# Stick-breaking attention layer: scores issued one slot ahead, a weight part behind the last block's product, lower parts first on VectorE

### Which function is being tuned?

```python
def sb_mixer(h, w_in, w_out):                      # h: RMS-normed x, 1024 x 1024
    q, k, v, gate = jnp.split(h @ w_in, 4, axis=-1)   # 16 heads of 64
    o = stick_breaking_attention(heads(q), heads(k), heads(v))
    return (o * jax.nn.silu(gate)) @ w_out

# one query block of 128 against all keys before it
z = jnp.einsum('bhqd,bhkd->bhqk', qb, kf) * scale
log_beta = jax.nn.log_sigmoid(z)
log_1m = jnp.where(mask, log_beta - z, 0.0)
after = lax.cumsum(log_1m, axis=3, reverse=True) - log_1m
a = jnp.where(mask, jnp.exp(log_beta + after), 0.0)
out = jnp.einsum('bhqk,bhkd->bhqd', a, vf)
...
x = x + y; return rmsnorm(x, final_g)
```

### Which lines change?

TensorE's slot now begins with the transposes of v and the projection part; the scores of the next block (in slot 15, of the next pair's block 0) come behind them and ahead of the products with v. Before, a slot began with its own block's scores, slots 0 and 8 with two blocks. VectorE takes the lower parts of `aT` first in a slot, then the sum into oT, then the lower parts of k and q and the gate product. GpSimd makes the weight parts in slots 1, 3, 5, 7, ... instead of 1, 2, 5, 6, ...

```diff
             def slot(p, par, s):                      # TensorE
-                q_late = is_first(p) and s == 0
-                if q_late:
-                    project_part(p, s)
-                if not is_tail(p):
-
-                    for block in {0: (s, s + 1), 1: ()}.get(s % 8, (s,)):
-                        scores(p, par, block)
                 if v_t_at(p, s) is not None:
...
-                if not is_tail(p) and s in proj_slots(p) and not q_late:
+                if not is_tail(p) and s in proj_slots(p):
                     project_part(p, s)
                 if isinstance(p, int):
                     for _ in range(EARLY_BY_SLOT.get((p, s), 0)):
                         project_out(*early.pop(0))
+
+                if is_first(p) and s == 0:
+                    scores(p, par, s)
+                if s < SLOTS - 1 and not is_tail(p):
+                    scores(p, par, s + 1)
+                elif not is_last(p) and not is_tail(p):
+                    scores(p + 1, 1 - par, 0)
 
                 for t, av, ahh, grp, j in av_at(p, s):
...
             def slot(p, par, s):                      # VectorE
-                evac = evac_at(p, s)
-                if evac:
-                    ...  (heads_lo of k, q)
-                if gate_at(p, s):
-                    ...  (gate product, L982)
-                if s % 4 == 1 and av_at(p, s - 1) and (not is_tail(p) or s < 9):
-                    ...  (sum into oT, L990)
                 for t, av, _, grp, j in (units_at(p, s - 1) if s else av_at(p, 0)):
                     ...  (lower parts of aT, L1000)
+                if s % 4 == 1 and av_at(p, s - 1) and (not is_tail(p) or s < 9):
+                    ...  (sum into oT)
+                evac = evac_at(p, s)
+                if evac:
+                    ...  (heads_lo of k, q)
+                if gate_at(p, s):
+                    ...  (gate product)
                 if s in (2, 6) and not is_first(p):
...
                 nc.gpsimd.tensor_tensor(a, a, rest[:, s % 2, S + 1 - width:S + 1], ALU.mult
                                         ).then_inc(a_ready, 1)
-                if s % 4 in (1, 2) and not is_last(p):
-                    n = 2 * (UNITS0 + 4 * p + s // 4 + 1) + s % 4 - 1
-                    lo_w(n, (UNITS0 + 1 + s // 4) % 2, s % 4 - 1)
+                if s % 2 and not is_last(p):
+                    part = s % 4 // 2
+                    lo_w(2 * (UNITS0 + 4 * p + s // 4 + 1) + part, (UNITS0 + 1 + s // 4) % 2, part)
```

More of the change, by code:

```diff
@@ L971, in slot @@
             def slot(p, par, s):
+                for t, av, _, grp, j in (units_at(p, s - 1) if s else av_at(p, 0)):
+                    rel = max(0, j - GQ * grp)
+                    dve.wait_ge(t_hi, t_base(p) + t + 1)
+                    if rel == GQ - 1:
+                        hi, lo = aT_pad[:, 0, P:2 * P], aT_pad[:, 1, P:2 * P]
+                    else:
+                        hi, lo = aT[:, av % 2, 0, rel * P:HALF], aT[:, av % 2, 1, rel * P:HALF]
+                    nc.vector.tensor_tensor(lo, t_ps[t % 2][:, rel * P:HALF], hi.bitcast(F32), ALU.subtract
+                                            ).then_inc(t_lo, 1)
+                if s % 4 == 1 and av_at(p, s - 1) and (not is_tail(p) or s < 9):
+                    _, _, ohh, grp, _ = av_at(p, s - 1)[-1]
+                    group = {1: -1, 5: 0, 9: 1, 13: 2}[s]
+                    dve.wait_ge(o_shift, 4 * p + group)
+                    rows = slice(HD * ohh, HD * ohh + HD)
+                    cols = slice(grp * HALF, (grp + 1) * HALF)
+                    nc.vector.tensor_tensor(oT[rows, cols], o_ps[rows, :], oT[rows, cols], ALU.add
+                                            ).then_inc(o_summed, 1)
                 evac = evac_at(p, s)
```

### What did one profiled run look like?

One profiled execution on the slowest core, in us unless ns is written; L12 is line 12 of the kernel. 1 busy time (PEld: TensorE's weight loads), 2 busy tenths in 40 slices (PEclk: granted clock), 3 DMA queues, 4 the chain that ended last, 5 costly groups with the idle time before them and its releaser, 6 DMA issues.

```text
span 701.0 us, 10872 instructions
## 1 busy us (share of the span) xinstructions
PE 673.1 (96%) x3426; PEld 565.2 (81%) x3426; DVE 483.1 (69%) x636; ACT 426.4 (61%) x795; POOL 308.0 (44%) x225
## 2 busy tenths in 40 slices
PE   5999999999999999999999999999999997999995
PEld 4787888888888888888888888888888776888884
DVE  5835657786678676867677667766776798735565
ACT  5614757676767676767676767666766674622322
POOL 2122544555464546454655464546363643315100
PEclk9999999999999999999999999999999998999998
DMA  7131310141114111510042014201421148522342
GB/s 284 46 95 41 94 43 16 63 119 32 31 57 124 31 32 37 135 39 22 23 135 60 15 31 120 75 15 30 120 60 30 60 136 295 201 91 90 121 146 95
DMA packets 28122, 57.64 MB, mean 82 GB/s; under 512 B 3376, under 2 KB 3376, under 8 KB 28080
## 3 DMA queue, kind: packets, MB, share of 16 engines
q1 hardware_dynamic: 25312, 51.13, 24.2%
q10 hardware_dynamic: 2736, 6.03, 2.3%
q0 software_dynamic: 32, 0.00, 0.0%
HBM read 37.23 MB, written 11.53 MB: 70 GB/s over the span
## 4 chain that ended last, share of the span: by engine, by line
PE 67%; DVE 12%; POOL 10%; issue 7%; ACT 3%; DMA 1%; POOLq 0%; DVEq 0%; ACTq 0%
PE proj_ps L486 31%; PE t_ps L644 8%; PE o_ps L632 8%; PE z_ps L561 8%; DVE rest L1016 7%; PE z_ps L581 5%; POOL a_group L1115 5%; POOL w_split L1091 5%; PE proj_ps L561 4%; PE o_ps L486 2%; DVE aT L1000 1%; DMA a_group<-x 1%; ACT stage L719 1%; ACT gate L776 1%; DVE gate L982 1%
## 5 line engine op out<-in xcount | busy, mean ns | idle before, releaser
L486 PE MATMUL proj_ps<-hT,w_split 128*128 128x512 f32 x1464 | 359.9, 394 | 2.1 <-DVE hT L889 1.4
L486 PEld LDWEIGHTS proj_ps<-hT,w_split 128*128 128x128 f32 x1464 | 269.9, 188 | 57.6 <-DVE hT L889 2.3
L1115 POOL TENSOR_TENSOR a_group<-a_group,rest 128x128 f32<-128x128 f32 (+7 forms) x128 | 160.6, 1257 | 279.2 <-DVE rest L1016 279.2
L1016 DVE TENSOR_TENSOR_SCAN rest<-rest,restart 128x128 f32<-128x128 f32 (+7 forms) x128 | 213.4, 1668 | 16.0 <-ACT rest L809 15.5
L1091 POOL TENSOR_TENSOR w_split<-w_raw,w_split 128x512 fp32r<-128x512 f32 x64 | 115.6, 1807 | 38.0 <-DVE w_split L851 38.0
L1000 DVE TENSOR_TENSOR aT<-t_ps,aT 128x512 fp32r<-128x512 f32 (+2 forms) x160 | 93.2, 607 | 40.1 <-ACT aT L794 38.8
L794 ACT ACTIVATE aT<-t_ps 128x512 fp32r<-128x512 f32 (+2 forms) x160 | 80.2, 532 | 65.8 <-PE t_ps L644 64.6
L581 PE MATMUL z_ps<-arena 128*128 128x512 f32 (+2 forms) x384 | 96.3, 366 | 0.3 <-DVE arena L938 0.3
L938 DVE TENSOR_TENSOR arena<-stage,arena 64x512 fp32r<-64x512 f32 x64 | 43.9, 686 | 69.4 <-ACT arena L739 68.8
L644 PE MATMUL t_ps<-ident,a_group 128*128 128x128 f32 x576 | 84.9, 275 | 4.7 <-POOL a_group L1115 4.4
L809 ACT ACTIVATE rest<-z_ps 128x128 f32<-128x128 f32 (+7 forms) x128 | 83.9, 655 | 8.9 <-PE z_ps L581 8.6
(11 more groups left out here) (86 smaller groups left out, 454.2 us busy)
## 6 DMA issues: line engine op xcount, KB each, us to landing
w_raw<-w_in SPq DMA_DIRECT2D x64, 256.0 KB, 2.7
arena<-arena SPq DMA_DIRECT2D x32, 256.0 KB, 4.3
wo_raw<-w_out SPq DMA_DIRECT2D x16, 256.0 KB, 3.7
o_hi_scratch<-o_split SPq DMA_DIRECT2D x14, 256.0 KB, 2.1
o_lo_scratch<-o_split SPq DMA_DIRECT2D x14, 256.0 KB, 2.4
hT<-o_hi_scratch SPq DMA_DIRECT2D x14, 256.0 KB, 4.9
hT<-o_lo_scratch SPq DMA_DIRECT2D x14, 256.0 KB, 5.8
a_group<-x SPq DMA_DIRECT2D x14, 256.0 KB, 3.4
```

Source lines behind the costliest of these rows:

```text
L486: mm = nc.tensor.matmul(bank[:, :], w_split[:, ring, wl, b, :], hT[:, hl, b, half * HALF:(half + 1) * HALF], start=(b == 0 and n == 0), st ...
L1016: nc.vector.tensor_tensor_scan(span, span, restart[:, S - 1:(S - 1 - width if width < S else None):-1], 0.0, ALU.mult, ALU.max).then_inc(s ...
L1115: nc.gpsimd.tensor_tensor(a, a, rest[:, s % 2, S + 1 - width:S + 1], ALU.mult).then_inc(a_ready, 1)
```

### What were the times without the change?

| what | value |
|---|---|
| median of 3 runs | 701.91 us (701.83 to 701.91) |
| the profiled execution | 702.83 us, its span 701.0 us |
| TensorE matmul busy | 673.1 us (96%) |
| VectorE busy | 483.1 us (69%) |
| ScalarE busy | 426.4 us (61%) |
| GpSimd busy | 308.0 us (44%) |
| granted TensorE clock | 0.992 |

### Faster or slower?

The edit cost 1.6% of the run time.

The changed kernel takes 713.84 us (median of 4 runs, 712.42 to 714.35) against 701.87 us of before: ratio 1.0162, 95% interval 1.0149 to 1.0176. The forecast was 699.4 us. The profiled executions take 712.42 and 702.83 us, their spans 710.6 and 701.0 us, 9.6 us apart (the medians are 12.0 us apart). Of the 9.6 us, 8.5 lie in the six full pairs: from the first transposes of slot 0 (126.51 before, 126.71 after) to the last of them ahead of the last pair (554.98 and 563.69) is 428.47 us before and 436.98 us after.

The account below looks back on a forecast made before the run. TensorE was taken to bound the kernel, so only its remaining waits could be won: 701.9 - 1.3 (13 halves) - 1.5 (last pair) = 699.1, stated as 699.4 us, range 696 to 703; faster 0.58, same 0.22, slower 0.20.

Parts of the forecast that it names:

- what the weight part's place is worth: Transposes of slots 8 and 0: waiting for GpSimd's product, behind the weight part, loses a half about 0.5 us.
- the term for VectorE's order: Last pair only: lower parts first remove the last 2.4 us of TensorE's wait; about 1.5 us stays gained.
- the scores: Scores one slot ahead: sigmoid not brought forward, ScalarE still evicts transposes first; scan counted 0.5 us later.
- the balance of a half: Each half: 0.1 to 0.4 us come back at the next projection; 0.1 us gained, 1.3 us over 13 halves.
- The way to the other side: Late weight part holds each next projection 0.9 us, 0.4 more than the half gains: 705.6 us; slower 0.20.
- The last pair: TensorE's 4.2 us wait for the padded lower part loses its last 2.4 us; about 1.5 us stays saved.

### Why was the prediction wrong?

**Main cause.** Both changes of order make VectorE's scan of the last, 1024-wide block end later, and the chain behind it (scan, GpSimd's product, the weight part now behind the product, the next projection) had only a quarter of a microsecond to spare. With the weight part moved alone the kernel takes 697.34 us, and the part is done 0.25 us before the projection that needs it. There the scan ends 3.55 us after the start of its slot's projection in one half pair and 4.05 us in the other; with the whole change it ends at 4.81 and 5.53 us. The next projection starts 1.06 to 1.22 and 1.27 us later, at the weight part's end: by the scan's delay, less up to 0.2 us. Scores ahead together with the weight part take 704.17 us, VectorE's order together with the weight part 703.06 us, all three 713.84 us.

Much of the delay is handed on from block to block. In slot 15 of the changed kernel the scan starts 0.44 us later than with the weight part moved alone (1.70 against 1.26 us after the projection) and takes 3.11 instead of 2.29 us, 0.82 us more: GpSimd's product of the block before, itself about 1.3 us later, ends only at 2.67 us, and the scan ends 2.14 us after it.

**Right: what the weight part's place is worth.** The prediction put a half pair's loss at the transposes of slots 8 and 0 at about 0.5 us and said that the part ahead of the product was behind it. With the part moved alone these waits are gone, the two slots lose 0.37 and 0.33 us (8.00 to 7.63 and 8.19 to 7.86 us), and the kernel takes 697.34 us against 702.25 us. Within the change the part still helps: without it, scores ahead and VectorE's order take 720.08 us.

**Wrong: the term for VectorE's order was left out.** The sum counted only its gain in the last pair and took the scan's delay from the scores alone. The new order by itself, with the scores in their own slot, puts the scan 0.59 and 0.67 us later. VectorE used to do the sum into oT and the k and q products while it waited for ScalarE's evictions, and now waits first. In the changed kernel its idle time ahead of the lower parts of aT is 154.2 us instead of 38.8 us, that ahead of the k and q products 4.7 us instead of 68.8 us:

```profile
DVE arena L938 <- ACT arena L739: 68.8, 28, 2.6
...
DVE aT L1000 <- ACT aT L794: 38.8, 51, 3.3
```

```profile
DVE aT L979 <- ACT aT L794: 154.2, 92, 3.4
...
DVE arena L938 <- ACT arena L739: 4.7, 2, 2.5
```

The work itself now stands between the lower parts and the scan. Of all of it the sum matters most: moving it alone behind the lower parts put the scan 0.44 and 0.67 us later. In slots 8 to 15 it stands right ahead of a scan. In slots 0 to 7 it acts through GpSimd: the gate product of oT, which needs the sum, falls behind block 5's scan and takes 2.79 us instead of 1.28 us, and block 5's product waits behind it and starts 0.65 us later in the half, although the scan ahead of it ends no later.

**Mis-sized: the scores.** The prediction said that scores ahead do not bring the sigmoid forward, since ScalarE still takes the transposes first, and counted the scan 0.5 us later. The direction was right; with VectorE's old order the scan ends 0.75 and 0.55 us later. ScalarE's part is seen in the trace: the sigmoid of the last block starts right behind the eviction of the transposes, 0.64 us after the slot's projection instead of 0.20 us, and the scan starts 0.43 us later. In slot 15 the scan also takes 2.60 instead of 2.29 us, beside a product that is late itself. Taking ScalarE's part away did not help: with its first sigmoid ahead of its evictions the scan ended no earlier (4.90 and 4.60 us), and the kernel took 707.12 us. With VectorE's scan ahead of the lower parts of aT as well it took 726.82 us, since the products with v then waited for the lower parts; the scan ended at 2.97 and 3.06 us, but mostly because the projection from which it is counted came 1.25 to 1.8 us later.

**Wrong: the balance of a half.** The prediction counted 0.1 us gained in each half pair, with the weight part done about 7.9 us after the start of the slot's projection (341.4 less 333.53) and the next projection due at 7.7 us. The part ends at 8.64 us (271.80 + 1.72 - 264.88) and 9.08 us (309.04 + 1.27 - 301.23). In most halves the transposes of slots 8 and 0 wait too, about 0.4 us. A pair takes 72.83 instead of 71.41 us in the mean, 1.4 us more; over six pairs that is 8.5 of the 9.6 us between the profiled spans.

**The way to the other side was named, and priced too low.** It was that the late part holds the projection 0.9 us in each half, 0.4 us more than the half gains, 705.6 us. The projection is held 1.1 to 1.3 us against the kernel in which only the part was moved.

**The last pair gave nothing.** The wait of 4.2 us for the padded lower part did vanish (0.3 us is left), as forecast. But the transposes behind it then waited 1.24 us for block 7's product (595.37 us), and the half pair up to them took 31.68 us (563.69 to 595.37) instead of 30.88 us (554.98 to 585.86). The forecast had counted 1.5 us as saved.

Left open: through what the scores ahead make the scans of the blocks before the last one late. ScalarE's order accounts for 0.43 us at the start of the last scan; for the rest no run separates ScalarE, VectorE and the waits between scans and products.

### What carries over to other kernels?

When work is put at the end of a chain because there is room, measure the room first: here it was 0.25 us, and two reorderings, each worth 0.55 to 0.75 us at the scan, used it up several times over. An engine's wait is a place where other ready work cost nothing here; an order that begins a slot with the item that is ready last turns that work into delay for everything behind it. A change made of several moves is worth taking apart: one of these three alone was worth 4.9 us, and the three together cost 12 us.

### What did the runs show of the hardware?

VectorE's scan and GpSimd's products shut each other out. The 1024-wide scan takes 2.29 us in the kernel with the weight part moved alone, where GpSimd is idle for all but the scan's first 0.12 us. With ScalarE's sigmoid moved ahead it started at 264.04 us beside a product that ended at 265.40 us, and took 3.52 us. It works the other way round too: a weight part takes 1.27 us by itself, but the one that began at 334.88 us in the kernel before, beside a scan until 337.08 us, took 3.29 us, 1.09 us of it after the scan. In these kernels a scan that was late at one block met the product of the block before and was later still (0.82 of the 1.26 us in slot 15 of the changed kernel).

The Trainium skill, "SBUF — State Buffer", section "SBUF: two separate sides", says that GpSimd and a VectorE instruction with two SBUF inputs take one port pair as an exclusive lock, that the one that starts first has it for the whole instruction and that "the other fully blocks". The trace agrees in both directions (3.52 and 3.29 us above).
